# A GpSimd weight conversion waits for the matmul unit emitted three units ahead of it

## The edit

`pace` lists, for every feed-forward unit, the count of TensorE's semaphore at which its matmuls are done. A conversion emitted after the flag `second` is set waits for the third entry from the end of that list as well. The flag is set ahead of the second sweep of the first layer and stays set. The 66 + 48 conversions are in part emitted before it; those of the weights of the second layer are emitted after it.

```diff
+    pace = []
+
     def convert(key):
         i = P.next("pc", 4)
-        s = P.step("convert", (("kept", f"conv_w{i}", 16),), key=key, lane=i, free=left["pc", i])
+        s = P.step("convert", (("kept", f"conv_w{i}", 16),), key=key, lane=i,
+                   free=left["pc", i] + (pace[-3:-2] if st.get("second") else []))
         left["pc", i] = [s["kept"]]
         there[key] = [s["kept"]]
@@ gu_unit
         hid_at[j, si] = s["hid"]
+        pace.append(s["up"])
         if last:
             let_go(("gu", idx, j), s["up"])
@@ dn_unit
         left["ps", bank] = [s["resid"]]
+        pace.append(s["dn"])
         if last:
             sb["h_at", m] = [s["resid"]]
@@ make_plan, between the two sweeps of a layer
         cslot, slot = slot, 1 - slot
+        st["second"] = True
         sbc = SBC[l]
```

## The program it belongs to

```python
def ffn_sublayer(h, mod, k0, g, w_gu, w_down):
    shift, scale, gate = mod[..., k0, :], mod[..., k0 + 1, :], mod[..., k0 + 2, :]
    n = rmsnorm(h, g) * (1 + scale) + shift
    gt, up = jnp.split(n @ w_gu, 2, axis=-1)
    return h + 0.5 * gate * ((jax.nn.silu(gt) * up) @ w_down)

for l in range(DEPTH):
    h = ffn_sublayer(h, mod, 0, norm_g[l, 0], ffn_w_gu[l, 0], ffn_w_down[l, 0])
    ...   # mixing: RG-LRU, chunked gMLP, 2-D Fourier
    h = ffn_sublayer(h, mod, 6, norm_g[l, 2], ffn_w_gu[l, 1], ffn_w_down[l, 1])
```

## The kernel as it stood

| | |
|---|---|
| time, median of 3 runs | 4960.18 us |
| profiled execution, time | 4952.55 us |
| profiled execution, span of the slowest core (core 4) | 4950.8 us |
| spans of the 8 cores | 4922.8 to 4950.8 us |
| TensorE matmuls busy | 4694.6 us (95%) |
| VectorE, ScalarE, GpSimd busy | 40%, 38%, 20% |
| granted TensorE clock, mean of core 4 | 0.983 |
| data moved by the core's DMA engines | 886.61 MB, 179 GB/s |
| of it by the queue that GpSimd feeds | 146.56 MB, 19.9% of 16 engines' span |
| conversions of feed-forward weights issued by GpSimd | 66 of 512 KB, 48 of 352 KB |

### Profiler output for the unedited kernel

How to read it: one execution, slowest core, us unless ns; L and a number is a source line. 1 busy time by engine, 2 the same in 40 slices (tenths; PEclk the granted TensorE clock), 3 DMA queues, 4 the chain that set the end, 5 groups by cost and what they waited for, 6 DMA issues and landing times.

```text
span 4950.8 us, 83535 instructions; the slowest of 8 cores (4922.8 to 4950.8 us)
## 1 busy us (share of the span) xinstructions
PE 4694.6 (95%) x28993; PEld 2735.8 (55%) x28993; DVE 1981.7 (40%) x3009; ACT 1866.9 (38%) x2853; POOL 1009.2 (20%) x955
## 2 busy tenths in 40 slices
PE   6987899999979999999999999999998899999998
PEld 3554556565446666655546655566654345556554
DVE  2225444544464433423222354434345543443422
ACT  2224433435465332313122253534346643342422
POOL 1412122313111221211121230312111132231220
PEclk9999999999999999999999999999999999999999
DMA  9987778788767867868575666656566654444534
GB/s 188 168 168 182 190 183 206 204 201 202 199 176 197 225 173 201 193 172 207 142 217 151 177 173 178 190 162 182 160 192 198 195 173 146 165 142 154 170 107 153
DMA packets 328820, 886.61 MB, mean 179 GB/s; under 512 B 36190, under 2 KB 99550, under 8 KB 327006
## 3 DMA queue, kind: packets, MB, share of 16 engines
q1 hardware_dynamic: 283630, 734.71, 47.0%
q0 software_dynamic: 44784, 146.56, 19.9%
HBM read 885.80 MB, written 200.07 MB: 219 GB/s over the span
## 4 chain that ended last, share of the span: by engine, by line
PE 78%; DMA 8%; DVE 5%; ACT 4%; issue 3%; SPq 1%; POOL 0%; DVEq 0%; ACTq 0%; POOLq 0%
PE ps L1681 22%; PE ps L1686 22%; PE ps L1699 21%; PE ps L1710 5%; PE ps L1734 4%; DMA arena<-wgu_s 2%; PE ps L1720 2%; DVE arena L2139 1%; DMA arena<-wgu_h 1%; DVE arena L2133 1%; DMA wgu_s<-arena 1%; ACT L1958 1%; DMA xc_d<-arena 1%; DMA hf_d<-arena 1%; ACT arena L1958 1%
## 5 line engine op out<-in xcount | busy, mean ns | idle before, releaser
L1681 PE MATMUL ps<-arena 128*128 128x384 bf16 (+2 forms) x7568 | 1453.8, 335 | 77.9 <-DMA arena<-wgu_s 25.2
L1686 PE MATMUL ps<-arena 128*128 128x384 bf16 (+2 forms) x7568 | 1442.0, 334 | 15.1 <-DVE arena L2012 15.1
L1699 PE MATMUL ps<-arena 128*128 128x384 bf16 (+2 forms) x7568 | 1310.7, 333 | 19.8 <-DVE arena L2021 14.9
L2012 DVE TENSOR_TENSOR arena<-arena,ps 128x384 bf16<-128x384 bf16 (+2 forms) x946 | 533.5, 568 | 1787.7 <-PE ps L1686 1366.9
L1681 PEld LDWEIGHTS ps<-arena 128*128 128x128 bf16 x7568 | 737.6, 98 | 625.2 <-issue 109.4
L1686 PEld LDWEIGHTS ps<-arena 128*128 128x128 bf16 x7568 | 743.3, 98 | 562.0 <-issue 31.9
L1699 PEld LDWEIGHTS ps<-arena 128*128 128x128 bf16 x7568 | 740.7, 98 | 561.8 <-issue 32.8
L1868 ACT ACTIVATE arena<-ps 128x384 bf16<-128x384 f32 (+2 forms) x946 | 467.7, 500 | 1422.6 <-PE ps L1681 1381.8
L2247 POOL TENSOR_TENSOR arena<-arena 128x768 f32<-128x768 f32 (+3 forms) x270 | 478.1, 1771 | 2028.4 <-ACT arena L1880 2024.1
L1880 ACT ACTIVATE arena<-arena 128x768 f32<-128x768 f32 (+4 forms) x344 | 268.1, 782 | 840.2 <-DVE arena L2021 466.3
L2021 DVE SCALAR_TENSOR_TENSOR arena<-ps,arena 128x384 f32<-128x384 f32 (+2 forms) x344 | 216.5, 630 | 577.6 <-PE ps L1699 577.3
(11 more groups left out here) (120 smaller groups left out, 2648.5 us busy)
## 6 DMA issues: line engine op xcount, KB each, us to landing
arena<-wgu_s SPq DMA_DIRECT2D x495, 512.0 KB, 5.1
arena<-wdn_s SPq DMA_DIRECT2D x352, 352.0 KB, 4.1
arena<-wmod_h POOLq DMA_DIRECT2D x72, 512.0 KB, 9.2
hT<-arena SPq DMA_DIRECT2D x48, 768.0 KB, 7.9
arena<-hT SPq DMA_DIRECT2D x96, 384.0 KB, 5.7
arena<-win_s SPq DMA_DIRECT2D x66, 512.0 KB, 5.6
wgu_s<-wgu_h POOLq DMA_DIRECT2D x66, 512.0 KB, 10.1
arena<-xc_d SPq DMA_DIRECT2D x64, 384.0 KB, 6.6
```

The lines of the kernel that those rows point to most:

```text
L1681: mm = e.matmul(M.PS[s["b0"]][:, 0:n], ap[:, kc * 256:kc * 256 + 128], x[:, kc, off:off + n], start=(kc == 0), stop=(kc == KC - 1))
L1686: mm = e.matmul(M.PS[s["b1"]][:, 0:n], ap[:, kc * 256 + 128:kc * 256 + 256], x[:, kc, off:off + n], start=(kc == 0), stop=(kc == KC - 1))
L1699: mm = e.matmul(ps[:, 0:n], ap[:, jj * 128:jj * 128 + 128], M.hid[:, j, off:off + n], start=(j == 0), stop=(j == JC - 1))
L2012: e.tensor_tensor(M.hid[:, s["j"], off:off + n], M.sg[s["q"]][:, 0:n], M.PS[s["b1"]][:, 0:n], ALU.mult).then_inc(S["hid"], 1)
```

## On the chip

About level: a run takes 0.36% less time than it did.

The kernel after takes 0.9964 of the time of the kernel before (95% interval 0.9952 to 0.9976). The medians are 4957.0 us before and 4939.5 us after, so about 18 us less, with an interval of 12 to 24 us. Both are over the executions in which no die of the chip ran at a lower granted clock; in those the kernel before took 4951.9 to 4962.9 us and the kernel after 4938.2 to 4943.5 us. The profiled executions took 4952.55 us before and 4939.66 us after, 12.9 us less.

What follows compares the result with a forecast made beforehand. The prediction took TensorE to bound the kernel, busy 95% of the span. Of 11.7 us of waits and about 5 us of slow restarts, about half would go: 4960 - 8 = 4952 us, 8 times in 10 between 4938 and 4966 us.

Steps and rivals of the forecast that it cites:

- TensorE bounds the kernel, and only its waits for converted weight tiles can be gained: TensorE is busy 95% of the span; from the first layer's second sweep to most of the second layer, 11.7 us of waits.
- The waits come from bursts of conversions, which the change spaces out: At a superblock's end, 2288 to 2307 us, GpSimd sends six conversions; with the change, one per three or four units.
- The terms at stake, 11.7 us of waits and about 5 us of slow restarts: TensorE's three waits for converted weight tiles, longest 5.0 us, plus slowed first matmul groups, about 2 us after one wait.
- only half of it, 8 us, would go: Loads of activation rows fall in the same places, so about half of the waits and slow restarts, 8 us, would go.
- bursts elsewhere were hidden by the seven slots: Outside the places with waits, the seven slots of weight tiles already hid conversion bursts; no gain was counted there.
- The way to a slower kernel, GpSimd held back ahead of its norms and casts: In-order GpSimd's waiting conversions delay norms and casts; doubling TensorE's 8.0 us cast wait gives 4968 us; slower by over 2%: 0.01.

## Looking back

### Why the prediction held in direction and was too small in size

The main cause of the measured gain: at two boundaries between blocks of tokens in the second sweep of the first layer, GpSimd ran out of other work and issued weight conversions as fast as its four lanes came free. Their bytes shared the DMA engines with the loads of TensorE's weight tiles, which then took up to 40.5 us from issue to landing; with the change it was up to 21.2 us (core 4, first boundary). TensorE needs a tile about 31 us after its load is issued, so it idled 10.9 us at the two boundaries (median of the cores) and then ran its first groups slowly. With the change the idle time is 0.0 us on every core and that stretch takes 328.8 instead of 344.3 us, 15.5 us less. With the bytes of the conversions there cut to 1/16 or 1/11, and no new wait, it takes the same 328.8 us; with the new wait in the second layer alone it takes 339.9 us and the kernel is no faster (1.0003).

The ratio of 0.9964 makes 4942 us out of the 4960 us that the prediction started from. That lies in its range of 4938 to 4966 us, near the lower end, and the gain is about twice the 8 us that it forecast.

Point by point:

- TensorE bounds the kernel, and only its waits for converted weight tiles can be gained: right as far as the runs tell. Of about 18 us (interval 12 to 24), 15.5 us are found in that one stretch. In another execution of the same program up to there, that of the kernel with the wait in the second layer alone, the stretch took 339.9 us, which would make 11.1 us. So a few us of the gain may lie elsewhere; no run shows where.
- The waits come from bursts of conversions, which the change spaces out: right. Before, three went out at once at 2288 us and three more within 19 us; after, one in 10.40 us. The prediction looked at that boundary only. On every core the boundary ahead of it cost more: near 2100 us core 4 waited 4.49 and 2.25 us, against 5.01 us at 2324 us.
- The terms at stake, 11.7 us of waits and about 5 us of slow restarts: right in size. The groups of eight matmuls behind the two long waits of core 4 started 2.74 and 1.88 us too late in sum, and those behind the wait of 2.25 us not at all, so 11.7 + 4.6 = 16.3 us. On core 4 the stretch with both boundaries took 345.7 us before; after the change it takes 328.8 us on each of the six cores that could be compared, 16.9 us less.
- That only half of it, 8 us, would go, since the loads of activation rows fall in the same places: this is the step that failed, a term of the sum that was mis-sized. All of it went: 15.5 us as the median of the cores, against the 8 us forecast. With the conversions cut to 1/16 of their bytes the row loads were still there, the conversions went out in a still tighter burst, and the weight tiles landed in 3.9 us in the median. With the full change the median was 18.3 us, so the other traffic does delay the loads, but a load has about 31 us before TensorE needs it. The reasoning halved a delay; what matters is on which side of that slack it ends. Cutting the longest landing from 40.5 to 21.2 us removes the whole wait.
- That bursts elsewhere were hidden by the seven slots: right for those of the second layer, where the wait alone gained nothing. The conversions of the first layer's first sweep are emitted before the flag is set, so the change does not touch their bursts, and no run tests them.
- The way to a slower kernel, GpSimd held back ahead of its norms and casts: did not happen. After the change GpSimd was idle 239.2 + 220.2 + 39.6 = 499 us ahead of conversions until TensorE's units ended (core 7, the three largest rows), yet TensorE's wait for its casts stayed where it was, 20.6 us over the whole span against 20.7 us before on that core. That the unit waited for lies three units back, so that GpSimd is let go before TensorE needs what stands behind the conversion, is the likely reason; no run with another distance shows it.

The Trainium skill, "DMA: Bandwidth & Descriptors", section "Issuing engines are not separate DMA queues", says that DMAs of the scalar, sync and gpsimd engines run on the same 16 DMA engines and interleave. By that, GpSimd's transfers can delay SyncE's, and the runs agree: cutting GpSimd's bytes alone took the landing of SyncE's tile loads from a median of 33.3 to 3.9 us.

The same section of the Trainium skill's "DMA: Bandwidth & Descriptors" holds that the time a sequencer needs to initiate a DMA is usually small relative to the DMA itself. Here it mostly was (0.32 us for a tile load that lands in 5.1 us in the median), but under the burst one issue took 18.18 us.

### What to carry to other kernels

Background transfers that are off the critical path still need a limit: without one, the engine that issues them sends a burst just where it has nothing else to do, and here that was a boundary where loads of activation rows fall as well. Either a wait on the progress of the bound engine or fewer transfers under way at once will do; both gave nearly the same here (0.9964 with the wait, 0.9978 with two lanes instead of four; the intervals overlap). To size the gain, compare the longest landing of the loads with the time their buffers give them (here 31 us against 40.5 us): shortening it to below that slack takes the whole wait away with its slow restart, and shortening it further gains nothing (18.3 and 3.9 us median landing, the same 328.8 us).

### What the runs showed of the hardware

When the DMA engines are busy with a burst, issuing can take long too: single issues of SyncE took 18.18 us before and 15.30 us with the wait in the second layer alone, against 0.32 us. From 2050 to 2135 us the longest issue was 5.9 to 18.2 us by core before, 4.2 to 5.8 us after the change, and at most 1.14 us on any core with the conversions' bytes cut to 1/16 or 1/11.

A short idle time of TensorE can cost more than its length. Core 4 before, TensorE idle from 2109.87 to 2114.36 us and from 2122.46 to 2124.71 us. The two windows are from just after each (busy us of TensorE, its weight loads, VectorE, ScalarE and GpSimd, with instructions; granted clock, share of the DMA engines, GB/s; a share can pass 1 in so short a window, as a packet counts where it starts):

```profile
2114.00:2118.00 4.00, 3.64 (x12) 1.75 (x13) 0.00 (x0) 0.49 (x1) 0.00 (x0) 0.50 1.03 147
```

```profile
2124.70:2128.00 3.30, 3.29 (x21) 2.00 (x22) 0.42 (x1) 0.49 (x1) 0.00 (x0) 1.00 1.00 354
```

After 4.49 us of idle time the granted clock was 0.50, the lower level of 1.2 GHz, and the first groups behind the wait started 2.52 and 2.56 us apart, about twice the 1.30 us at 2.4 GHz. Behind the idle time of 2.25 us the granted clock was 1.00 and the groups kept their 1.30 us.

The GB/s of a window undercounts conversions. Those cut to 1/16 or 1/11 are 22 of 512 KB and 16 of 352 KB, and GpSimd's queue then shows 130.50 MB instead of 146.56 MB: 16.06 MB less, which is 15/16 and 10/11 of the bf16 bytes that they write. The float32 bytes that they read are twice as many. So 164 GB/s in the burst (2080 to 2120 us, core 4 before) against 213 GB/s from the same point of the program after the change does not say that the DMA engines did less; their share was 1.00 and 0.98.
